# The value projection of a gated linear attention layer, moved block by block into the layer's own loop; decay masks read from PSUM

### What does this kernel compute?

```python
def _mixer_gla(h, w_in, gate_w2, gate_b, norm_g, w_out):     # 4 heads, DK 128, DV 256
    proj = jnp.matmul(h, w_in)
    q = heads(proj[..., :512], 128) * 128 ** -0.5
    k = heads(proj[..., 512:1024], 128)
    v = heads(proj[..., 1024:2048], 256)                     # the value projection
    r = proj[..., 2048:3072]
    gl = proj[..., 3072:].reshape(bn, s, 2, 16)
    log_a = jax.nn.log_sigmoid(gl @ gate_w2 + gate_b) / 16.0
    o = gla_forward(q, k, v, log_a[0]) + gla_backward(q, k, v, log_a[1])
    return (_rmsnorm(o, norm_g) * jax.nn.silu(r)) @ w_out
# gated delta layer: g = -exp(a_log) * softplus(x + dt_bias); decays are exp of its sums over a chunk
```

### What does the change do?

Section `b_r` now comes ahead of `b_v`. Its outputs are copied out of PSUM, and one SiLU over the whole tile follows. The first value block is multiplied after `b_r`; blocks 1 to 3 are multiplied inside the loop, in halves (24 matmuls each, one for each 128 tokens) at the second and fourth group of the first three heads. Their outputs go to PSUM bank 3, are copied out at the second group of the next head, and the weight splits of blocks 2, 3 and of the first `b_out` block stand in the loop as well. The sums of squares take one half of PSUM bank 2 for each head, and the inverse roots are formed for each head. The log gates move from `b_v` to `b_r`. In the gated delta layer the four masks are copied to PSUM once and scaled from there; softplus leaves its result in PSUM.

```diff
+        Section("b_r", cols(b_in, B_R), 4),
         Section("b_v", cols(b_in, B_V), 4),
-        Section("b_r", cols(b_in, B_R), 4),
...
 # ScalarE
-            split_section(act, split_hi, SEC["b_v"], b_v, extra=v_more)
-            split_section(act, split_hi, SEC["b_r"], table_evac(SEC["b_r"], RG, ACT.Silu))
+            split_section(act, split_hi, SEC["b_r"], table_evac(SEC["b_r"], RG, ACT.Copy), extra=r_more)
+            act.preload_act_table_set("silu_and_others")
+            act.wait_ge(acc_free, SEC["b_r"].o0 + 4 + 8)
+            act.activation(RG[:], RG[:], ACT.Silu)
+            for h in range(2):
+                split_hi(act, SEC["b_v"], 1, 1, h)
...
             act.preload_act_table_set("natural_log_exp_and_others")
+            b_v(0)
...
                 if h and p == 1:
+                    b_v(h)
                     head_copy(h - 1)
-                elif h == 2 and p == 3:
-                    head_std(0)
+                elif h and p == 3:
+                    head_std(h - 1)
...
+                if h < 3 and p > 1:
+                    split_hi(act, SEC["b_v"] if h < 2 else SEC["b_out"], (h + 2) % 4, (h + 2) % 4, p - 2)
...
 # VectorE
+                s_lo, s_uo, m_b, m_f = (pm[:, 3, i * P:i * P + P] for i in range(4))
                 for tk in range(NT):
-                    v.tensor_scalar(LF[:, 2 * h + tk], slo[:, 0:P], gcol(gd, 0, tk, h), None, ALU.mult)
+                    v.tensor_scalar(LF[:, 2 * h + tk], s_lo, gcol(gd, 0, tk, h), None, ALU.mult)
...
+            def masks_in_psum():
+                for i, m in enumerate((slo[:, 0:P], suo[:, 0:P], maskb[:, P:2 * P], maskf[:, 0:P])):
+                    c.tick(v.tensor_copy(pm[:, 3, i * P:i * P + P], m))
+                c.wait()
...
+                if 3 <= g <= 12 and g % 4 in (0, 3):
+                    n_ = (g - 3) // 4
+                    split_lo(v, SEC["b_v"] if n_ < 2 else SEC["b_out"], (n_ + 2) % 4, (n_ + 2) % 4, (g + 1) % 4)
...
 # TensorE
             pe.wait_ge(ab_in, 1)
+            pe.wait_ge(gm_l, 8)
...
-            pe_section(pe, SEC["b_v"], hrhs, tok_major=True)
             pe_section(pe, SEC["b_r"], hrhs)
+
+            def value_tile(b, tk):
+                ...
+                o_ = pm[:, 3 if b else 0, tk * T:tk * T + T]
+                tc, slot = slice(tk * P, tk * P + P), (s.t0 + 2 * b) % 4
+                for i in range(KT):
+                    w_hi, w_lo = whi[:, slot:slot + 2, i], wlo[:, slot:slot + 2, i]
+                    pe.matmul(o_, HH[:, i, tc], w_hi, start=i == 0, stop=False)
+                    pe.matmul(o_, HL[:, i, tc], w_hi, start=False, stop=False)
+                    m = pe.matmul(o_, HH[:, i, tc], w_lo, start=False, stop=i == KT - 1)
+                if tk == 1:
+                    m.then_inc(w_used, 2)
+            pe.wait_ge(la_ok, 1)
+            for tk in range(NT):
+                value_tile(0, tk)
...
                     values(h - 1)
                 elif h and p == 2:
                     value_sums(h - 1)
+                if h < 3 and p % 2:
+                    value_tile(h + 1, p // 2)
```

More of the change, by code:

```diff
@@ L538, in pe_first, with pe_section @@
                 m.then_inc(w_used, 1)
-        def pe_section(pe, s, rhs, tok_major=False, free=None, ready=None, after=None):
+        def pe_section(pe, s, rhs, free=None, ready=None, after=None):
             if s.name not in NORM_OF:
                 pe.wait_ge(acc_free, s.o0 + 4)
-            block_ = pe_block(pe, s, rhs, tok_major, free, ready)
+            block_ = pe_block(pe, s, rhs, free, ready)
             def body(b, u, last, j):
@@ L549, in pe_section, with pe_block @@
             over_blocks(pe, s, body)
-        def pe_block(pe, s, rhs, tok_major=False, free=None, ready=None):
+        def pe_block(pe, s, rhs, free=None, ready=None):
             def body(b, u, last, j, only=(0, 1)):
@@ L578, in body @@
                     slot, q = (s.t0 + 2 * u + h) % 4, out_slot(s, u, h)
[L579 to L598, removed]
+                    for i in range(k):
+                        hh, hl = rhs(k0 + i)
+                        pe.matmul(acc[:, q, 0:T], whi[:, slot, i], hh, start=first and i == 0, stop=False)
+                        pe.matmul(acc[:, q, 0:T], whi[:, slot, i], hl, start=False, stop=False)
+                        m = pe.matmul(acc[:, q, 0:T], wlo[:, slot, i], hh, start=False, stop=final and i == k - 1)
                     m.then_inc(w_used, 1)
@@ L1074, in series @@
             size = (2 * NH, NH)[n]
-            return pm[:, 2 + n, P:P + size] if i == 1 else spt[i][:, 0:size]
+            return pm[:, 2, P:P + size] if i == 1 else spt[i][:, 0:size]
         def y_bank(q):
@@ L1572, in b_qk, with b_v @@
                                scale=P ** -0.5 if b < 2 else 1.0).then_inc(acc_free, 1)
-            def b_v(b, u, h, j):
+            def b_v(b):
                 tile_done(act, SEC["b_v"], b, 1)
-                act.activation(VT2[:, h, ds(b * COLS, COLS)], acc[:, out_slot(SEC["b_v"], u, h), 0:T], ACT.Copy)\
-                   .then_inc(acc_free, 1)
+                act.activation(VT2[:, :, b * COLS:b * COLS + COLS],
+                               pm[:, 3 if b else 0].rearrange("p (k c) -> p k c", k=NT), ACT.Copy).then_inc(acc_free, 2)
             def log_gate(q):
@@ L1599, in qk_more, with r_more @@
                     log_gate(0)
-            def v_more(b):
+            def r_more(b):
                 if b:
@@ L1619, in head_std @@
             def head_std(i):
-                act.wait_ge(l2_sum, 2 * i + 2)
-                inv_sqrt(act, RS[:, 2 * i:2 * i + 2], pm[:, 3].rearrange("p (e t) -> p e t", e=2), T, 0, l2_std)
+                act.wait_ge(l2_sum, i + 1)
+                inv_sqrt(act, RS[:, i], pm[:, 2, 0:T], T, 0, l2_std)
             def heads_hi(i):
@@ L1638, in _ @@
                 if h and p == 1:
+                    b_v(h)
                     head_copy(h - 1)
-                elif h == 2 and p == 3:
-                    head_std(0)
+                elif h and p == 3:
+                    head_std(h - 1)
                 elif h == 3 and p == 2:
                     heads_hi(0)
+                if h < 3 and p > 1:
+                    split_hi(act, SEC["b_v"] if h < 2 else SEC["b_out"], (h + 2) % 4, (h + 2) % 4, p - 2)
             head_copy(3)
-            head_std(1)
+            head_std(3)
             heads_hi(1)
@@ L1730, in conv_a, with softplus @@
                                 G[:, ds(2 * b + h, 1)], ALU.mult).then_inc(acc_free, 1)
-            def softplus(n, dst):
+            def softplus(n):
                 x, ax, e, s_ = (series(n, i) for i in range(4))
@@ L1743, in softplus @@
                 c.link(v.tensor_scalar(ax, ax, 2.0, None, ALU.mult))
-                c.link(v.scalar_tensor_tensor(dst, x, 0.0, ax, ALU.max, ALU.add))
+                c.link(v.scalar_tensor_tensor(ax, x, 0.0, ax, ALU.max, ALU.add))
             def magnitude(n):
@@ L1761, in log_decays @@
                 for tk in range(NT):
-                    c.link(v.scalar_tensor_tensor(dat[:, tk * NH:tk * NH + NH], dtt[:, tk * NH:tk * NH + NH], -1.0,
+                    c.link(v.scalar_tensor_tensor(dat[:, tk * NH:tk * NH + NH], series(0, 1)[:, tk * NH:tk * NH + NH], -1.0,
                                                   dtb[:, NH:], ALU.mult, ALU.mult))
@@ L1765, in log_decays @@
                 c.link(v.tensor_tensor(DATL[:], dat[:], DATH[:].bitcast(F32), ALU.subtract))
-                c.link(v.tensor_scalar(dtt[:], dtt[:], 1e-37, None, ALU.max))
+                c.link(v.tensor_scalar(dtt[:], series(0, 1), 1e-37, None, ALU.max))
                 c.link(v.tensor_copy(dsk[0:64, NH:], dsk[0:64, 0:NH:2]))
@@ L1777, in _ @@
             split_section(v, split_lo, SEC["conv_a"], conv_a, extra=a_more)
-            softplus(0, dtt[:])
+            softplus(0)
             log_decays()
@@ L2004, in gates @@
                 magnitude(1)
-                softplus(1, gd[:].rearrange("p t c -> p (t c)"))
+                softplus(1)
                 v.wait_ge(ez, 2)
                 for tk in range(NT):
-                    c.link(v.scalar_tensor_tensor(gd[:, tk], gd[:, tk], -1.0, gab[:, 16:32], ALU.mult, ALU.mult))
+                    c.link(v.scalar_tensor_tensor(gd[:, tk], series(1, 1)[:, 16 * tk:16 * tk + 16], -1.0, gab[:, 16:32], ALU.mult,
+                                                  ALU.mult))
                 v.nop().then_inc(ab_in, 1)
+                masks_in_psum()
             def gcol(t_, d, tk, h):
@@ L2014, in decay_sides @@
             def decay_sides(h):
+                s_lo, s_uo, m_b, m_f = (pm[:, 3, i * P:i * P + P] for i in range(4))
                 for tk in range(NT):
-                    v.tensor_scalar(LF[:, 2 * h + tk], slo[:, 0:P], gcol(gd, 0, tk, h), None, ALU.mult)
-                    ins = v.tensor_scalar(LB[:, 2 * h + tk], suo[:, 0:P], gcol(gd, 1, tk, h), None, ALU.mult)
+                    v.tensor_scalar(LF[:, 2 * h + tk], s_lo, gcol(gd, 0, tk, h), None, ALU.mult)
```

(40 more changed lines are left out.)

### What does the profiler show before the change?

How to read it: one execution, slowest core, us unless ns; L and a number is a source line. 1 busy time by engine, 2 the same in 40 slices (tenths; PEclk the granted TensorE clock), 3 DMA queues, 4 the chain that set the end, 5 groups by cost and what they waited for, 6 DMA issues and landing times.

```text
span 1561.9 us, 27505 instructions
## 1 busy us (share of the span) xinstructions
PE 1428.2 (91%) x10981; PEld 1374.3 (88%) x10981; DVE 1012.4 (65%) x1739; ACT 774.1 (50%) x1211; POOL 396.3 (25%) x340
## 2 busy tenths in 40 slices
PE   4989999989898999898988889999999987999998
PEld 4989998988898999898878879999997976899997
DVE  5687868557676665669655557874465565876443
ACT  3434466574363433464573445664354634666333
POOL 1555774304300000157372400730005000200000
PEclk9899999999899999989999999999999999999999
DMA  9954553233746745625310005455553510365540
GB/s 355 365 163 133 165 162 109 82 108 121 238 155 218 226 157 162 208 81 162 109 55 1 1 1 162 139 186 181 178 167 97 178 39 10 127 189 184 174 155 28
DMA packets 202480, 223.74 MB, mean 143 GB/s; under 512 B 7608, under 2 KB 197723, under 8 KB 200317
## 3 DMA queue, kind: packets, MB, share of 16 engines
q1 hardware_dynamic: 201072, 220.67, 43.8%
q10 hardware_dynamic: 1293, 1.47, 0.3%
HBM read 221.07 MB, written 1.05 MB: 142 GB/s over the span
## 4 chain that ended last, share of the span: by engine, by line
PE 73%; DVE 13%; ACT 6%; issue 3%; DMA 2%; POOL 2%; SPq 0%; DVEq 0%; ACTq 0%; POOLq 0%
PE acc L596 18%; PE acc L598 17%; PE acc L597 17%; DVE GB L1814 2%; POOL H L967 1%; PE acc L530 1%; ACT whi L463 1%; PE acc L537 1%; DVE wlo L473 1%; PE acc L531 1%; DMA raw<-in_w_ffn_in 1%; DMA XIN<-in_x 1%; DVE SQX L940 1%; POOL AM L1185 1%; PE pm L2346 1%
## 5 line engine op out<-in xcount | busy, mean ns | idle before, releaser
L596 PE MATMUL acc<-HH,whi 128*128 128x256 f32 x1744 | 500.2, 287 | 26.3 <-issue 10.6
L463 ACT ACTIVATE whi<-raw 128x1024 fp32r<-128x1024 f32 (+2 forms) x380 | 378.8, 1029 | 241.3 <-PE acc L598 194.1
L597 PE MATMUL acc<-HL,whi 128*128 128x256 f32 x1744 | 495.1, 284 | 0.0
L598 PE MATMUL acc<-HH,wlo 128*128 128x256 f32 x1744 | 494.7, 284 | 0.0
L473 DVE TENSOR_TENSOR wlo<-raw,whi 128x1024 fp32r<-128x1024 f32 (+2 forms) x292 | 339.3, 1194 | 206.3 <-ACT whi L463 203.7
L596 PEld LDWEIGHTS acc<-HH,whi 128*128 128x128 f32 x1744 | 333.1, 191 | 34.0 <-issue 22.2
L597 PEld LDWEIGHTS acc<-HL,whi 128*128 128x128 f32 x1744 | 332.9, 191 | 0.3 <-issue 0.2
L598 PEld LDWEIGHTS acc<-HH,wlo 128*128 128x128 f32 x1744 | 332.8, 191 | 0.0
L473 POOL TENSOR_TENSOR wlo<-raw,whi 128x1024 fp32r<-128x1024 f32 x88 | 217.8, 2494 | 426.7 <-DVE wlo L473 272.1
L596 PE MATMUL acc<-HIDH,whi 128*128 128x256 f32 x688 | 195.7, 284 | 6.4 <-ACT whi L463 4.5
L598 PE MATMUL acc<-HIDH,wlo 128*128 128x256 f32 x688 | 195.4, 284 | 0.0
(11 more groups left out here) (542 smaller groups left out, 2531.1 us busy)
## 6 DMA issues: line engine op xcount, KB each, us to landing
raw<-in_mlp_w SPq DMA_DIRECT2D x64, 1024.0 KB, 5.3
raw<-in_w_in SPq DMA_DIRECT2D x36, 1024.0 KB, 5.3
raw<-in_w_ffn_in SPq DMA_DIRECT2D x22, 1024.0 KB, 5.3
raw<-in_a_w_in SPq DMA_DIRECT2D x16, 1024.0 KB, 5.7
raw<-in_b_w_in SPq DMA_DIRECT2D x12, 1024.0 KB, 5.3
raw<-in_w_ada_mix SPq DMA_DIRECT2D x8, 1024.0 KB, 5.6
ADR<-in_w_ada_ffn SPq DMA_DIRECT2D x8, 1024.0 KB, 11.1
raw<-in_w_ssm_out SPq DMA_DIRECT2D x8, 1024.0 KB, 5.3
```

The source lines that it names most:

```text
L463: act.activation(whi[:, (s.t0 + 2 * u + h) % 4, 0:k], raw[:, place(s, b, u) % 4, 0:k, h * P:h * P + P], ACT.Copy).then_inc(hi_ready, 1)
L596: pe.matmul(acc[:, q, 0:T], whi[:, slot, i], hh, start=first and i == 0, stop=False)
L597: pe.matmul(acc[:, q, 0:T], whi[:, slot, i], hl, start=False, stop=False)
L598: m = pe.matmul(acc[:, q, 0:T], wlo[:, slot, i], hh, start=False, stop=final and i == k - 1)
```

### What were the times without the change?

| what | before |
|---|---|
| median of 3 runs | 1563.12 us (1562.01 to 1563.95) |
| the profiled execution | 1563.59 us, span 1561.9 us |
| PE (TensorE) busy | 1428.2 us, 91% |
| DVE (VectorE) busy | 1012.4 us, 65% |
| ACT (ScalarE) busy | 774.1 us, 50% |
| chain that ended last | PE 73%, DVE 13%, ACT 6% |
| 1260 to 1280 us: PE, DVE, ACT busy; granted clock | 16.71, 13.84, 8.54 us; 0.95 |
| 1280 to 1300 us | 15.19, 11.50, 7.44 us; 0.97 |
| 1300 to 1320 us | 14.52, 11.88, 6.38 us; 0.91 |
| mask scaling `GM<-maskf` on DVE, min / median / max | 274 / 276 / 2416 ns, 8 times |
| mask scaling `LF<-slo` on DVE | 273 / 278 / 1697 ns, 16 times |
| exponentials' table load after `b_r` | 1.28 us at 1254.33 us |

### What was predicted before the run?

The value section was taken to lie on TensorE's path: 19.5 us removed ahead of the loop against 14 us of loop growth, net -5.5; delta layer net -3. 1563.1 - 5.5 - 3 = 1554.6, stated as 1554.5 us; range 1547 to 1561.

### Faster or slower?

Run time went down by 1.4%.

The changed kernel takes 1539.04 us (median of 4 runs, 1537.54 to 1541.39), the kernel before 1562.57 us beside it: ratio 0.9863, 95% interval 0.9842 to 0.9883. By the medians it is 23.5 us faster, by the ratio 21.4 us; the forecast was 1554.5 us, 8 us faster, with a range that ended at 1547. The profiled execution took 1537.66 us, its span is 1535.9 us, 26.0 us less than before.

A forecast was written before the change was run, and what follows sets the result against it.

The forecast's parts named there:

- the price of the mask stalls: Delta layer: TensorE waited 5.3 us for convolutions behind slow mask scalings and 2.1 us for LB; about 4 of 7.4 won.
- how much of the value matmuls the loop absorbs: Linear layer's loop: of 17.1 us of matmuls for three value blocks, 6 us were put as absorbed in gaps.
- What leaves the path ahead of the loop: Ahead of the loop: the value section's 26.3 us move out, its first block returns after b_r; about 19.5 us removed.
- about 1 us of waits: Ahead of the loop: the log gates, moved beside b_r, keep about 1 us of waits there.
- a part of the 5.7 us under the SiLU: After b_r: the first value block returns with 5.7 us, partly hidden under the SiLU and the exponentials' table load.
- the four blocks of `b_r`: Ahead of the loop: as many matmuls as the value section's four blocks, 22.9 us to their last eviction at 1253.93.
- What the loop takes back: Linear layer's loop: three value blocks return with 17.1 us of matmuls; the loop grows by 14 us.
- at its place: Loop: engines work in order, so a half block of 2.85 us fills only the gap where it stands.
- splits, evictions and roots: Loop: six splits each on ScalarE and VectorE, four evictions and more small inverse roots cost about 3 us.
- the recorded waits of one instruction group (9.4 us): Loop: the scores' matmuls waited 9.4 us for VectorE's SS in 60 us, a sign of room there.
- 1 us of cost: Delta layer: the four mask copies to PSUM and the wait for all masks cost 1 us.
- whether PSUM would end it: Delta layer: if reading PSUM ends the mask stalls, scalings of 0.28 us lasting up to 2.4, net is -3 us.

### Why was the prediction wrong?

The direction and both places were right, the size was not: 8 us were forecast, 23.5 came. The main cause of the outcome is two gains. The decay masks, scaled from PSUM, no longer wait for GpSimd: their stretch in the delta layer is 13.3 us shorter, 11.6 us with that part alone. And the value projection left the path ahead of the loop (19.3 us), while the loop grew by only 7.8 us, a net of 11.5 us. Two terms of the sum failed: the price of the mask stalls, and how much of the value matmuls the loop absorbs.

- **What leaves the path ahead of the loop.** Forecast: 19.5 us, that is 26.3 us of the value section less 5.7 us for its first block and about 1 us of waits. Measured from the last eviction of the section before: 52.6 us became 33.3, 19.3 us less, and 33.3 to 33.5 in every kernel with that part. The size was right, by another sum than the forecast's. The first block's matmuls cost nothing: they start at 1214.57 us and are done while ScalarE, from 1215.7 to 1222.7, loads a table, forms the SiLU, writes two splits, loads the next table and evicts the block. The stretch from the last eviction of `b_r` to the first `KQ` grew by 7.0 us (2.4 to 9.4), of which 1.4 us are the log gates, and the rest, 5.6 us, is that work of ScalarE. The forecast put a part of the 5.7 us under the SiLU and charged them all the same; that ScalarE's work came to nearly as much is luck. A small slip beside it: the four blocks of `b_r` take 23.1 us from 1230.84 to 1253.93, not 22.9.
- **What the loop takes back.** Forecast: 14 us, from 17.1 us of matmuls with 6 us absorbed in the gaps "at its place", plus 3 us for splits, evictions and roots. Measured: 7.8 us. The splits were sized well: with all twelve cut to one eighth the loop was 2.7 us shorter. The absorption was the term of wrong size: 7.8 - 2.7 = 5.1 us remain for matmuls, evictions and roots together, so at least 12 of the 17.1 us were absorbed, twice the forecast. Head 0, without value products and sums, absorbed 5.7 - 3.6 = 2.1 us; heads 1 and 2 took 5.7 us of matmuls each and grew by 0.7 us beside the splits. The step that failed read the gaps from the recorded waits of one instruction group (9.4 us). They understate the room: TensorE's busy time before, 11.21 of 16 us from 1284 to 1300, left 4.8 us in one head, and 16.3 of 16.5 us was filled once the splits were short.
- **The clock was left out.** Before, TensorE was granted 0.89 from 1268 to 1284 us and 0.87 from 1300 to 1313; in the changed kernel 1.00 from 1224 to 1288. With 21 of 24 of the in-loop matmuls left out and all else as in the changed kernel, the grant was 0.78 to 0.97 and the loop took 68.5 us instead of 63.8. So these matmuls do not only fit, they mostly keep the rest at full speed. Not always: in the kernel with the value part alone the grant was 0.89 in head 0, that head took 1.6 us longer, and the loop 65.3 us. The Trainium skill says in "TensorE: Matmul & The Clock Gate", section "Part 1: The HAM clock gate", that the clock follows how busy the engine has been of late. These rows agree, with 0.78 and 1.00 in the same stretch of the program. An estimate of the clock's share in the 12 us: head 1 took 15.8 us before, at 0.89, and 14.3 us with the masks alone, at 1.00, so the clock gave back about 1.5 us there. Head 2 ran at 1.00 in both kernels and head 3 kept its length within 0.1 us. That leaves about 10 us for filled gaps. It rests on one profiled execution of each kernel.
- **The masks.** Forecast: 3 us net, 4 of TensorE's 7.4 us of waits for VectorE less 1 us of cost. Measured: 105.9 us became 92.6 in the delta layer, and 94.3 with the mask part alone, which took 1551.2 us beside 1559.7 (ratio 0.9952, interval 0.9918 to 0.9986). That total alone would not exclude the forecast's 3 us; the stretch does. Some of the gain was lost behind it, where the stretch to the last eviction of `b_qk` took 1.7 and 1.8 us longer than before. This is the step that failed most. It priced the stalls by TensorE's wait rows, though VectorE set the pace: it was busy 9.6 to 9.8 of each 10 us from 700 to 750 us. On such an engine a stall goes to the end nearly whole. Nine scalings were longer than their median by 12.5 us in all (five by 1.4 to 2.1 us, four by 0.6 to 1.1 us); the 48 scalings from PSUM are 0.065 us longer each, 3.1 us. The difference, 9.4 us, is what the stretch from the first scaling to the end of the last lost, within 0.2 us: 49.3 us became 39.7. Another 1.2 us came from `gd` and what follows it, where one instruction had lasted 2.2 us and now 0.17, and where the four copies to PSUM cost 0.9 us, as forecast. Most of the rest came from TensorE's matmuls behind, which no longer start at the low clock (the first decay sums took 8.6 us from first to last start, then 6.8).
- **Why the masks stalled.** The forecast left open whether PSUM would end it. It did. A `tensor_scalar` with its mask in SBUF waited for the GpSimd instruction under way: with GpSimd's splits cut to one eighth the long rows were gone but for two, and these ran beside the two splits that had kept their size. With one mask operand in SBUF and one in PSUM none waited, and the kernel took 1532.7 us beside 1559.3. The Trainium skill, "SBUF — State Buffer", section "Who interferes with whom", has this as a rule: VectorE and GpSimd share one pair of ports under an exclusive lock, VectorE takes it in its two-port modes, which `tensor_scalar` can enter, and with at most one SBUF input outside these modes it does not contend. All three kernels agree: up to 2.4 us from SBUF alone, 0.34 us from PSUM, 0.34 us from one of each. Which mode an instruction ran in stands in no row; that the scaling from SBUF alone was the faster one when it did not wait (0.28 us) fits.

The rest is not of the change. The loop's end to the kernel's end took 248.4 to 252.2 us in all traces, and the first 300 us differ by up to 10 us between executions.

### What carries over to other kernels?

Before pricing a stall by who waits for it, look whether the stalled engine is itself full in that stretch: if it is busy 96% of the time, sum the stalls by their excess over the median, not the waits of the engine behind. An operand moved from SBUF to PSUM can make each instruction nearly a quarter slower (0.28 to 0.34 us) and the stretch a fifth shorter (49.3 to 39.7 us), when GpSimd works beside it. When work is moved into a loop whose engines wait for one another, take the room from the busy time of each round, not from wait rows of one group, and read the granted clock: below 1.00 the added matmuls may bring back time that the others lose, here about 1.5 us.

### What was not expected of the hardware?

- Taking 126 matmuls of some 15 us out of a loop made it 4.7 us longer (63.8 to 68.5 us), at a granted clock of 0.78 to 0.97 instead of 1.00.
- Between two GpSimd splits issued back to back VectorE got one scaling through and then waited for the whole second split: 2.47 and 2.39 us in a row. GpSimd itself lost next to nothing: its pairs took 4.71 to 4.85 us beside scalings from SBUF and 4.72 to 4.77 us beside scalings from PSUM.
- The stall falls on the next instruction that takes its tensors from SBUF alone, and not on `tensor_scalar` only: with softplus kept in PSUM the two `dat` rows (`scalar_tensor_tensor`) fell from 2.3 us each to 0.19, and the next two rows, `DATH` (a cast) and `DATL` (`tensor_tensor`), which read SBUF, rose from 0.19 and 0.23 us to 2.06 and 2.33. In that place next to nothing was won: the four took 5.2 us before and 4.9 after.
